# Expert rows gathered in runs of 32 V rows and 32 U rows in turn, in place of four and four

**Trace summary.** How to read it: one execution, slowest core, us unless ns; L and a number is a source line. 1 busy time by engine, 2 the same in 40 slices (tenths; PEclk the granted TensorE clock), 3 DMA queues, 4 the chain that set the end, 5 groups by cost and what they waited for, 6 DMA issues and landing times. The chain is left out here.

```text
span 3711.7 us, 27545 instructions
## 1 busy us (share of the span) xinstructions
PE 1970.6 (53%) x9448; PEld 1074.7 (29%) x9448; DVE 2049.4 (55%) x4581; ACT 297.3 (8%) x687; POOL 2509.6 (68%) x2183
## 2 busy tenths in 40 slices
PE   6976655755843277566533376567432233333455
PEld 5865511544521044344201043234110000000011
DVE  2499555688458844653586744643676644443220
ACT  2111100011000001101000001100000000000000
POOL 0067666877667766775677766775777777777765
PEclk8987876875976578687756588678765555566569
DMA  6598999998999999999999999999998999999998
GB/s 220 185 331 302 344 357 338 377 360 313 391 358 337 328 371 390 360 367 348 376 346 363 345 383 382 357 372 337 362 346 321 324 354 366 357 365 378 375 367 307
DMA packets 442170, 1286.15 MB, mean 347 GB/s; under 512 B 39408, under 2 KB 157936, under 8 KB 442032
## 3 DMA queue, kind: packets, MB, share of 16 engines
q0 software_dynamic: 313344, 1140.99, 82.7%
q1 hardware_dynamic: 126224, 134.48, 10.8%
q10 hardware_dynamic: 2464, 8.91, 0.6%
HBM read 1274.50 MB, written 9.44 MB: 346 GB/s over the span
## 5 line engine op out<-in xcount | busy, mean ns | idle before, releaser
L853 DVE CUSTOM_DVE_ANT_0 ring<-ring,u_x 128x1024 f32<-128x1024 f32 x1088 | 1313.3, 1223 | 1207.9 <-DMA ring<-in_peer_u_dram,u_idx 1197.8
L615 POOL DMA_INDIRECT ring<-in_peer_v_dram,v_idx x1088 | 1250.7, 1150 | 596.8 <-PE ps L1185 309.8
L615 POOL DMA_INDIRECT ring<-in_peer_u_dram,u_idx x1088 | 1254.6, 1153 | 586.9 <-issue 319.2
L1185 PE MATMUL ps<-ring,spread 128*32 128x512 f32 x4352 | 894.6, 936 | 1420.1 <-DMA ring<-in_peer_v_dram,v_idx 1416.7
L1185 PEld LDWEIGHTS ps<-ring,spread 128*32 128x32 f32 x4352 | 181.1, 146 | 2027.2 <-issue 2026.6
L1226 PE MATMUL ps<-wbuf,actT 128*128 128x256 f32 (+1 forms) x2944 | 704.0, 399 | 60.6 <-DMA wbuf<-in_w_in_dram 25.9
L1226 PEld LDWEIGHTS ps<-wbuf,actT 128*128 128x128 f32 (+1 forms) x2944 | 561.9, 194 | 236.8 <-issue 137.4
L940 DVE MAX8 work<-work 128x8 f32<-128x128 f32 (+3 forms) x432 | 109.8, 322 | 52.8 <-ACT work L818 51.1
L944 DVE FIND_INDEX8 work<-work 128x8 uint32<-128x128 f32 (+3 forms) x432 | 133.5, 328 | 0.0
L853 DVE DVE_READ_ACCUMULATOR2_ANT hidden<- 128x1 f32 x1088 | 89.3, 82 | 0.0
L1226 PE MATMUL ps<-wbuf,ring 128*128 128x256 f32 x368 | 85.0, 394 | 2.1 <-ACT ring L693 0.7
(11 more groups left out here) (151 smaller groups left out, 1268.9 us busy)
## 6 DMA issues: line engine op xcount, KB each, us to landing
wbuf<-in_w_in_dram SPq DMA_DIRECT2D x55, 1024.0 KB, 14.7
wbuf<-in_peer_w_q_dram SPq DMA_DIRECT2D x40, 1024.0 KB, 18.0
wbuf<-in_w_out_dram SPq DMA_DIRECT2D x20, 1024.0 KB, 17.0
ring<-in_peer_u_dram,u_idx POOLq DMA_INDIRECT x1088, 6.4
ring<-in_peer_v_dram,v_idx POOLq DMA_INDIRECT x1088, 6.4
x_v<-x_scratch ACTq DMA_DIRECT2D x8, 512.0 KB, 7.3
out_dram<-x_v ACTq DMA_DIRECT2D x8, 512.0 KB, 5.9
x_in<-in_x_prompt_dram SPq DMA_DIRECT2D x7, 512.0 KB, 10.6
```

The source lines that it names most:

```text
L615: pool.indirect_dma_start(ring[:, at % RING, :], None, table, bass.IndirectOffsetOnAxis(ap=idx, axis=0)).then_inc(landed[at % RING], 16)
L853: ch.put(v_.tensor_tensor_reduce(out=row, in0=row, in1=u_x[:, u % UXBUF, :], scale=1.0, scalar=0.0, op0=ALU.mult, op1=ALU.add, accum_out=h ...
L1185: mm = pe.matmul(ps[j:j + 32, B_ACC + c, :], spread[:, 32 * t:32 * t + 32], tile[:, 512 * c:512 * c + 512], start=(t % 32 == 0), stop=(t % ...
```

**Timings so far.**

- time, median of 3 (lowest, highest): 3719.29 us (3701.43, 3723.29)
- profiled execution: 3713.66 us, span 3711.7 us
- busy: PE, DVE, GpSimd, ACT: 1970.6, 2049.4, 2509.6, 297.3 us
- DMA: 1286.15 MB, mean 347 GB/s
- the gathers' queue: 1140.99 MB, 82.7% of 16 engines' span
- mean granted TensorE clock: 0.719 of full speed

**Reference program.**

```python
x = x + mixed @ w_out                       # attention and retention
# peer(rms_norm(x)), in blocks of 128 tokens
q = (xblk @ w_q).reshape(128, 8, 2, 128)
s = jnp.einsum('thcd,hcnd->thcn', q, sub_keys)
sv, si = lax.top_k(s, 16)
...
top_s, pos = lax.top_k(cand, 16)            # 8 heads x 16 = 128 experts a token
g = jax.nn.softmax(top_s, axis=-1)
u = u_table[expert]
hid = gelu(jnp.einsum('thkd,td->thk', u, xblk))
v = v_table[expert]
return jnp.einsum('thk,thkd->td', g * hid, v)
```

**Change tried.** In a segment that has both kinds, the plan lists 32 V rows and then as many U rows, and so on in turn, in place of four and four; a block of 128 has four such rounds in place of 32. The quads of PE, the ring, the eight leading U rows of a segment and the segments of a single kind stay as they are. Where each trunk step stands in the list is worked out from its length, which does not change.

```diff
 QUAD = 4
+RUN = 32
 LEAD = 8
...
-    at, n = lead, len(vs) // QUAD
+    at, n = lead, len(vs) // RUN
     for q in range(n):
-        items += vs[QUAD * q:QUAD * q + QUAD]
+        items += vs[RUN * q:RUN * q + RUN]
         to = min(len(us), lead + -(-len(us) * (q + 1) // n))
         items += us[at:to]
         if us and at < len(us) == to:
```

**Estimate beforehand.** The prediction took the gathers to bound the kernel, at a DMA share of 0.97. V runs 85, U runs 90 and PE's products 10 gave +185 us on 3719: 3900 us, between 3770 and 4050.

**Outcome.** Run time went up by 0.99%.

With runs of 32 V and 32 U rows the kernel took 3755.36 us (median of 10 runs, 3735.90 to 3772.08), against 3719.53 us before (10 runs, 3701.43 to 3730.89). The ratio is 1.0099 with a 95% interval from 1.0072 to 1.0125: 36 us slower. The forecast was 3900 us, with a range that began at 3770.

What follows compares the result with a forecast made beforehand.

Steps and rivals of the forecast that it cites:

- The step on U runs beside top-k work: About 370 U gathers, some 40%, fall in top-k stages and each costs 0.2 to 0.3 us more: 90 us.
- pure U beside top-k work: Trace window 300 to 360 us: 35 gathers in 60 us, 1.71 us each, DVE busy 56.4 us, DMA share 0.88.
- The step on V runs: 896 V gathers beside U cost up to 0.19 us more each, 170 us, about half hidden by weight loads: 85 us.
- The rate for pure V: Trace window 3600 to 3700 us: 63 gathers in 100 us, 1.59 us each, slots coming back four at a time.
- The step on PE's products: PE's products, 704.0 us in all, share V runs with twice the V matmuls per gather, which may add 10 us.
- the rate at a DMA share of 0.97: Between 1200 and 1950 us, 463 gathers of 512 KB take 750 us, 1.62 us each with weight loads among them.

**Why the prediction was wrong: DVE was late as forecast, PE was not, and a gain was left out.**

The forecast added 185 us, 85 for V runs, 90 for U runs and 10 for PE's products; 36 us were measured.

**The main cause of the 36 us.** In a run of 32 U rows beside attention or top-k work DVE has 37 to 39 us of dots and 12 to 21 us of trunk work, 49 to 59 us together, where a U run without trunk work takes 46 us; a ring of ten slots lets the gathers run only ten ahead. With four and four the same stretch held 16 dots. Seven such U runs took 395.1 us in place of 344.0. Shown by: with four and four put back in the middle halves of the segments beside the trunk of blocks 5 to 8 the kernel took 3708 us, less than the 3723 us of the old order; and with every dot replaced by a reduction of half its length, runs of 32 were 50 us faster than four and four (3501 against 3551 us), while with reductions of a dot's full length they were 48 us slower (3675 against 3627 us). Counted by when their slots come back, that is, ten gathers later, the seven runs cost 53 us with dots, 52 with full-length reductions, and -10 with half-length ones.

**The step on U runs beside top-k work** (370 gathers, 0.2 to 0.3 us more each, 90 us): the mechanism held, DVE late in a run of its own rows. The count was too high and the place too narrow. From the first to the last top-k scan of each block only 172 U gathers of the mixed segments are issued; the seven runs hold 224 gathers and cost 51 us, 0.23 us each, and three of the seven lie beside attention, which the forecast left out. (Counted ten gathers later, the eighth U run of the same quarters cost 6 us too.) The row that it took for pure U beside top-k work, 300 to 360 us, is an attention and retention stage: no top-k scan runs between 202 and 472 us. That its price fits is therefore in part luck.

**The step on V runs** (896 gathers at up to 0.19 us, half hidden, 85 us): this failed, and is the largest error. V runs of 32 cost nothing: all of them together took 1425.5 us in place of 1393.7, and 29.5 of those 31.8 us are the stall that only changed its place; counted ten gathers later they took 1365 us in place of 1412. The rate for pure V came from the last 100 us, 63 gathers or 1.59 us each. Two things were wrong with it. The last of the 63 starts at 3692.98 us, so they came 1.50 us apart. And this is the sample block with 64 rows, whose quads use two groups of PE's columns in place of four. Its quad in the kernel before, then one of a full block in the kernel after, both while the granted clock was 1.00 of full speed:

```profile
3635.68 3.63 PE L1185 MATMUL ps<-ring,spread 128*32 128x512 f32 x16 [2.81 <-DMA ring<-in_peer_v_dram,v_idx]
```

```profile
1659.80 1.92 PE L1186 MATMUL ps<-ring,spread 128*32 128x512 f32 x16 [1.84 <-DMA ring<-in_peer_v_dram,v_idx]
```

At that clock a quad of a full block takes about half as long. At a low clock it does not (3.6 us each between 3400 and 3500 us in the kernel before, at 0.62), and in that stage too V runs of 32 cost next to nothing, so how much of the wrong rate is the shape of the quads is not shown. Where the trunk is done, three V runs of block 6 took 1.36 to 1.41 us a gather in place of 1.42 to 1.49, and those of block 7 1.39 to 1.46 in place of 1.38 to 1.45.

**The step on PE's products** (10 us): not resolved. The products grew from 704.0 to 719.0 us of busy time in the profiles, and the stretches with the most of them cost about 3 us at the most.

**What was left out: the order has a gain.** The forecast took the rate at a DMA share of 0.97 for a floor that no order could lower. But four and four holds four slots for each quad through the whole stream; in a U run every slot comes back by itself. With the half-length reductions GpSimd waited 450.9 us for PE in place of 542.0, and a U run without trunk work went at 1.28 us a gather. In the kernel with real dots some of it shows as the 12.6 us won back after the last of the seven U runs. That single releases are the reason was not tried by itself; that the order gains once DVE is fast is shown.

**The blocking of gathers** by dots is real but does not explain the difference of the two orders. Replacing the dots by one-source reductions of about the same length gave 95 us with four and four (3723 to 3627) and left the difference at 48 us. The Trainium skill, page "SBUF — State Buffer", section "Who interferes with whom", says that a DVE instruction with two SBUF inputs contends with a GpSimd instruction that reads SBUF, and that a reduction on this chip does not. The trace agrees, if a gather, whose row numbers lie in an SBUF tile, counts as such an instruction: it took 3.02 and 4.29 us under trains of two and three dots and 0.95 to 0.98 us on average beside reductions. With dots some of the lateness in U runs may still be blocking: in three of the seven DVE was busy for only 86 to 90% of the time from its first dot to its last, and waited 5 to 9 us for rows. Why the loss is 36 us with dots and 48 us with reductions stays open. Two candidates were not isolated: V gathers free of dots got shorter, 1.05 in place of 1.15 us, and the reductions of 32 rows take DVE 41 us in place of 38.

**What to carry to other kernels.**

Grouping this stream by consumer paid off only where each consumer alone, with its other work of that stretch, kept up with the stream; compare its busy time for a whole run with the time of the run's transfers, stage by stage, and group only where it fits. How the ring's depth or the length of the runs would shift that was not tried. A rate borrowed from another part of the trace must come from a stage of the same kind, from instructions of the same shape, and from a window without a tail in which nothing is issued. And a wait can hide inside an issuing instruction: here the slot wait for DVE read 42 us until the stretching was taken away, and 551 us after.

**What the chip showed that was not expected.**

- A DMA share of 0.97 to 0.98 was no ceiling: stretches with four and four at 370 to 384 GB/s show 0.98 to 1.00, and a U run with short reductions moved 406 GB/s at 1.02; there all but two of the 32 gathers were followed by the next after 1.24 us (0.94 busy and 0.30 to the next), GpSimd's own pace.
- A gather issued in a train of DVE instructions with two operands in SBUF ends 0.8 to 0.9 us after the train: 3.02 us for two dots, 4.29 us for three, where 0.93 us is the undisturbed length. With one-source reductions in place of the dots the old order took 95 us less than its 3723 us.
